# Interleaving each token tile's RMSNorm with the last two column chunks of a residual projection

**Profiler page.** One profiled execution on the slowest core, in us unless ns is written; L12 is line 12 of the kernel. 1 busy time (PEld: TensorE's weight loads), 2 busy tenths in 40 slices (PEclk: granted clock), 3 DMA queues, 4 the chain that ended last, 5 costly groups with the idle time before them and its releaser, 6 DMA issues.

```text
span 3068.0 us, 36877 instructions; the slowest of 8 cores (3047.1 to 3068.0 us)
## 1 busy us (share of the span) xinstructions
PE 2280.9 (74%) x14199; PEld 1229.0 (40%) x14408; DVE 928.8 (30%) x1482; ACT 497.3 (16%) x750; POOL 360.8 (12%) x349
## 2 busy tenths in 40 slices
PE   0492699468765949656444595998998989989985
PEld 0271257234432435322233343444544535445442
DVE  1304410445430130003400113333433333423426
ACT  1222211211110021111133202110101101101013
POOL 1101000000000020000133202110101101101000
PEclk9995799679987969877655597999999999999997
DMA  5441354814337424495499831673755745737544
GB/s 93 98 64 61 42 69 62 227 33 52 43 58 163 74 28 55 78 161 91 57 148 145 122 55 14 62 90 38 68 77 50 83 54 56 90 38 69 74 53 152
DMA packets 419320, 241.61 MB, mean 79 GB/s; under 512 B 228910, under 2 KB 411838, under 8 KB 414348
## 3 DMA queue, kind: packets, MB, share of 16 engines
q0 software_dynamic: 355408, 176.43, 47.1%
q1 hardware_dynamic: 63740, 62.81, 6.9%
HBM read 392.16 MB, written 23.45 MB: 135 GB/s over the span
## 4 chain that ended last, share of the span: by engine, by line
PE 65%; DVE 9%; DMA 9%; issue 6%; ACT 6%; POOL 3%; SPq 2%; DVEq 0%; ACTq 0%; POOLq 0%
PE psA L326 20%; PE psB L326 14%; PE psB L855 10%; PE psA L855 9%; PE psA L462 2%; PE psB L462 2%; ACT s_RA L1042 2%; SPq L97 2%; DMA s_ws<-w_out 1%; DMA s_RA<-cache_mem_k 1%; DMA s_ws<-w_xv 1%; DMA s_ws<-w_xk 1%; POOL s_xs L351 1%; DVE s_RA L376 1%; POOL s_RB L351 1%
## 5 line engine op out<-in xcount | busy, mean ns | idle before, releaser
L326 PE MATMUL psA<-s_RA,s_ws 128*128 128x512 bf16 (+3 forms) x4092 | 720.5, 335 | 36.2 <-ACT scr L417 14.1
L326 PEld LDWEIGHTS psA<-s_RA,s_ws 128*128 128x128 bf16 (+1 forms) x4176 | 362.9, 100 | 389.6 <-issue 78.4
L326 PE MATMUL psB<-s_RA,s_ws 128*128 128x512 bf16 (+1 forms) x2886 | 487.7, 325 | 3.2 <-ACT scr L417 0.2
L855 PE MATMUL psA<-s_ws,s_RB 128*128 128x512 bf16 x1339 | 324.4, 383 | 51.8 <-DMA s_ws<-w_out 49.1
L326 PEld LDWEIGHTS psB<-s_RA,s_ws 128*128 128x128 bf16 x2944 | 250.2, 98 | 233.5 <-issue 0.3
L855 PE MATMUL psB<-s_ws,s_RB 128*128 128x512 bf16 x1340 | 319.9, 379 | 8.9 <-DVE s_RB L1147 7.4
L855 PEld LDWEIGHTS psA<-s_ws,s_RB 128*128 128x128 bf16 x1368 | 134.1, 99 | 213.6 <-issue 58.3
L855 PEld LDWEIGHTS psB<-s_ws,s_RB 128*128 128x128 bf16 x1368 | 133.4, 98 | 170.2 <-issue 10.4
L861 DVE TENSOR_TENSOR s_RH<-psA,s_RH 128x512 f32<-128x512 f32 x144 | 99.4, 690 | 278.9 <-PE psA L855 277.5
L861 DVE TENSOR_TENSOR s_RH<-psB,s_RH 128x512 f32<-128x512 f32 x144 | 99.3, 689 | 171.6 <-PE psB L855 169.9
L1125 DVE TENSOR_SCALAR s_RB<-s_RB,s_ovm 128x64 f32<-128x64 f32 x44 | 11.2, 255 | 395.6 <-ACT s_RB L1124 395.6
(11 more groups left out here) (221 smaller groups left out, 2012.0 us busy)
## 6 DMA issues: line engine op xcount, KB each, us to landing
s_ws<-w_in POOLq DMA_DIRECT2D x30, 1024.0 KB, 9.1
s_ws<-w_ffn_gate POOLq DMA_DIRECT2D x44, 512.0 KB, 7.7
s_ws<-w_ffn_up POOLq DMA_DIRECT2D x44, 512.0 KB, 7.6
s_ws<-w_ffn_down POOLq DMA_DIRECT2D x20, 1024.0 KB, 9.6
s_RA<-cache_mem_k POOLq DMA_DIRECT2D x64, 256.0 KB, 8.9
s_RA<-cache_mem_v POOLq DMA_DIRECT2D x64, 256.0 KB, 8.0
s_RH<-x_all SPq DMA_DIRECT2D x9, 1024.0 KB, 17.4
y_all<-s_RH SPq DMA_DIRECT2D x9, 1024.0 KB, 4.5
```

Of the source, the lines that this page charges most:

```text
L326: last = pe.matmul(PSG[psg][0:ncol, a:b], lhsT=WS[slot][:, kc, j * 128:j * 128 + ncol], rhs=xT[:, kc, a:b], start=(kc == 0), stop=(kc == K ...
L855: last = pe.matmul(po, lhsT=aT[:, kc, t * 128:(t + 1) * 128], rhs=wv[:, kc, 0:512], start=(kc == 0), stop=(kc == nk - 1))
```

**Old kernel.**

- time, two runs: 3073.35 and 3259.55 us, median 3166.45 us
- time of the profiled execution: 3069.39 us
- its span, slowest core: 3068.0 us
- spans of the eight cores: 3047.1 to 3068.0 us
- TensorE matmul busy: 2280.9 us, 74%
- VectorE / ScalarE / GpSimd busy: 30% / 16% / 12%
- granted TensorE clock, 1040 to 1084 us (matmuls of the projection): 1.00
- granted TensorE clock, 1087 to 1138 us (norms): 0.51, TensorE busy 15.6 of 51 us
- DMA share, 1087 to 1138 us: 0.00

**Computes.**

```
h = h + a @ w_out                                   # 1152x2048 by 2048x2048
x = h * rsqrt(mean(h*h, axis=-1) + 1e-6) * norm_x   # needs all 2048 columns of a token
q = x @ w_xq
...
h = h + a2 @ w_xo
x = h * rsqrt(mean(h*h, axis=-1) + 1e-6) * norm_ffn
g, u = x @ w_ffn_gate, x @ w_ffn_up
```

**Patch.** For the projections by `w_out` and `w_xo`, the first two column chunks run as before. Then both remaining slabs are taken at once, and for each token tile chunk 2, chunk 3 and the tile's `norm_T` are emitted one after the other. While this runs, `slab_hold` keeps both slots from being given to later slabs; the prefetch of the next stage's weights follows the ninth norm. The nine `norm_T` calls after the projection are gone. The projections of the feed-forward block (`w_ffn_down`) are as before.

```diff
+    slab_hold = [None]
+
     def _free(slot):
         r = resident.get(slot)
+        if r is not None and slab_hold[0] is not None and r >= slab_hold[0]:
+            return False
         return r is None or r <= slab_state['used'] - 2
...
-    def lin_tm_residual(nslab, nk, aT, akeys, defer_last=False):
-        for c4 in range(4):
+    def lin_tm_residual(nslab, nk, aT, akeys, defer_last=False, after_tile=None):
+        n_plain = 4 if after_tile is None else 2
+        for c4 in range(n_plain):
...
             prefetch()
+        if after_tile is None:
+            return
+        slab_hold[0] = slab_state['used']
+        sls = [next_slab(), next_slab()]
+        views = [_wview(sl, nk) for sl in sls]
+        for t in range(9):
+            for c4 in (2, 3):
+                wv, wkeys = views[c4 - 2]
+                g, b = tm_slots[tm_ctr[0] % 6]
+                tm_ctr[0] += 1
+                po = PSG[g][:, b * 512:(b + 1) * 512]
+
+                def fn(t=t, po=po, wv=wv):
+                    last = None
+                    for kc in range(nk):
+                        last = pe.matmul(po, lhsT=aT[:, kc, t * 128:(t + 1) * 128], rhs=wv[:, kc, 0:512],
+                                         start=(kc == 0), stop=(kc == nk - 1))
+                    return last
+                S.op('pe', fn, reads=wkeys + akeys, writes=[('ps', g, b)])
+                S.op('dve', lambda t=t, c4=c4, po=po: dve.tensor_tensor(
+                    out=RH[:, t, c4 * 512:(c4 + 1) * 512], in0=po, in1=RH[:, t, c4 * 512:(c4 + 1) * 512], op=ALU.add),
+                    reads=[('ps', g, b), ('h', t)], writes=[('h', t)])
+            after_tile(t)
+        slab_hold[0] = None
+        prefetch()
...
-        lin_tm_residual(4, KC, RB, AK)
+        lin_tm_residual(4, KC, RB, AK, after_tile=(lambda t: norm_T(RH[:, t, :], [('h', t)], 128, 1, RA, t * 128, ('xT', t))) if stop >= 3 else None)
...
-        for t in range(9):
-            norm_T(RH[:, t, :], [('h', t)], 128, 1, RA, t * 128, ('xT', t))
         lin_fm_to(RB, AK, RA, xk)
...
-        lin_tm_residual(4, KC, RB, AK)
+        lin_tm_residual(4, KC, RB, AK, after_tile=(lambda t: norm_T(RH[:, t, :], [('h', t)], 128, 3, RA, t * 128, ('xT', t))) if stop >= 6 else None)
...
-        for t in range(9):
-            norm_T(RH[:, t, :], [('h', t)], 128, 3, RA, t * 128, ('xT', t))
```

More of the change, by code:

```diff
@@ L828, in build, with _wview @@
     tm_ctr = [0]
-    def lin_tm_residual(nslab, nk, aT, akeys, defer_last=False):
-        for c4 in range(4):
-            sl = next_slab()
[L833 to L838, removed]
+    def _wview(sl, nk):
+        if nk * 512 > 4096:
+            return WW[sl], [('ws', 2 * sl), ('ws', 2 * sl + 1)]
+        return WSF[sl][:, 0:nk * 512].rearrange("p (k n) -> p k n", k=nk), [('ws', sl)]
+    def lin_tm_residual(nslab, nk, aT, akeys, defer_last=False, after_tile=None):
+        n_plain = 4 if after_tile is None else 2
+        for c4 in range(n_plain):
+            sl = next_slab()
+            wv, wkeys = _wview(sl, nk)
             dl = defer_last and c4 == 0 and nk > 1
```

**Forecast.** Bound in turn by matmul groups (3.45 us) and nine norms (54.6 us a site). Norms 12, clock 4.5, weight waits 11 and 7 us: about 34 us a site, 69 us on 3069.4 us, giving 3138 us, range 3100 to 3185.

**Effect.** The edit cost 4.0% of the run time.

The changed kernel takes 3196.27 us in the median of its runs, the kernel before 3073.81 us; the ratio is 1.040, 95% interval 1.0365 to 1.0435: 4% slower, some 122 us. The forecast was 3138 us (3100 to 3185), slower: the direction holds, the size was put at little more than half, and the time lies above the range. Three of the ten runs of the kernel before, the 3259.55 us among them, and three of the eleven of the changed one ran at a lower granted clock on some of the cores and are left out of the ratio. The profiled execution took 3189.36 us.

A forecast was written before the change was run, and what follows sets the result against it.

The forecast's parts named there:

- The main cause: In the tile loop at both sites, TensorE waits for each norm before its transposes: 67 us for nine against 54.6, 12 more.
- the clock: After each idle stretch in the loop, transposes and first matmuls run at the low clock: 0.5 us a tile, 4.5 a site.
- The norm itself: Per tile in the loop: TensorE waits 5.5 us for add, square, root, reciprocal and scaling, then transposes 1.9 us; 7.4 us.
- The weights: Two new waits a site: 11 us for the fourth chunk's slab, 7 us for the next stage's first slab.
- The way to the other side: Not slower: weights land within what they must cover, clock stays high, leaving 2 times 12 us, 3093 us; within 2%: chance 0.34.
- Far slower: In the loop, the half clock would have to hold through the matmul groups too; no size given.

**Why the direction was right and the size wrong.**

**The main cause, foreseen.** Each tile's transposes were put into TensorE's stream ahead of the next tile's matmuls, and they need the result of add, square, root, reciprocal and scaling on three other engines. TensorE takes its instructions in order, so nothing covers that chain: it idles 6.2 us a tile. That the order in the stream is what counts was shown by moving only the transposes and the gain multiply one tile later, with every other instruction and every weight wait kept: the kernel went from 1.040 to 0.989 of the time before, and a tile from 17.0 to 7.8 us.

**The step that failed: the clock.** The forecast gave 0.5 us a tile to the first matmuls behind each wait, which run at the half clock (slow transposes were already in its 1.9 us). They measured 1.7 us a tile in the mean: the first matmul group of a tile took 5.2 us in the mean, and 5.4 to 5.6 us in nine of sixteen, for 3.45 us. Over eighteen tiles that is about 22 us more than forecast. The 0.5 us was read from one row, the first output group of the next projection on core 6 before the change, which lost only 0.1 us. The trace before had dearer restarts. The first two lines are of core 6, at the first site, the next two of core 7:

```profile
1138.65 8.11 PE L326 MATMUL psA<-s_RA,s_ws 128*128 128x512 bf16 x47 [0.22 <-issue]
1146.59 7.96 PE L326 MATMUL psB<-s_RA,s_ws 128*128 128x512 bf16 x47
...
1125.43 10.11 PE L326 MATMUL psA<-s_RA,s_ws 128*128 128x512 bf16 x48
1135.38 7.96 PE L326 MATMUL psB<-s_RA,s_ws 128*128 128x512 bf16 x48
```

From one output group to the next it is 7.94 us on core 6 and 9.95 us on core 7, where later groups need 7.80. Over the eight cores this restart cost 0.1 to 2.2 us at the first site and 1.1 to 2.8 us at the second, so the core that was read showed the cheapest of them.

The whole price of the clock, slow transposes included, is larger. With each gap filled by matmuls that nobody needs, the granted clock rose from 0.80 to 1.00, a tile fell from 16.6 us in the mean to 14.0 us, and the kernel from 1.040 to 1.022 of the time before, 45 us by the traces. The Trainium skill, "TensorE: Matmul & The Clock Gate", section "HAM oscillation — how this bites in real kernels", describes such a loop with waits for DMA in the place of waits for other engines: the matmuls behind each wait start slow, and the transition is paid in each turn. This trace agrees, with 0.80 granted in each tile's 17 us.

**The norm itself, 0.6 us a tile too low.** The forecast had 7.4 us a tile beside the matmuls: 5.5 us of waiting and 1.9 us of slow transposes. It measured 8.0 us: 6.3 us from the end of the second group to the transposes and 1.7 us of transposes. The forecast took square, root and reciprocal at 2.33 us, from the start of a square (1088.57) to the start of a scaling (1090.90). In the kernel before these belong to different tiles, as the order shows, in which the reciprocal runs ahead of the root:

```profile
1088.57 1.91 ACT L345 ACTIVATE s_xs<-s_RH 128x2048 bf16<-128x2048 f32 x1 [25.44 <-PE psD L370]
...
1090.52 0.15 DVE L349 RECIPROCAL s_stat<-s_stat 128x1 f32<-128x1 f32 x1
1090.66 0.20 ACT L347 ACTIVATE s_stat<-s_stat 128x1 f32<-128x1 f32 x1
```

Within one tile of the new loop the three take 2.86 us (1139.94 to 1142.80). This overlap is also why a norm cost only 6.1 us before: the next tile's square ran on ScalarE beside the present tile's gain multiplies on VectorE. With the gap filled and the clock at 1.00 the norm in the loop still takes 7.1 us (14.0 less 6.9). So even without the clock the loop gave the norms a dearer place, not a free one.

**The weights, right in kind and somewhat low.** The forecast was 11 us and 7 us a site, 36 us in all. With the norms taken out of the loop and only the holding of the slots and the late prefetch kept, the kernel took 1.016 of the time before, and the two sites 28 and 16 us more, 44 us. The waits for the fourth chunk's slab were 11.3 and 11.7 us, as said. The wait for the next stage's first slab at the first site was 13.2 us on the slowest core, not 7. Its GpSimd issued four 1024 KB loads of w_xq behind the last scaling, and the first landed 15.3 us after its issue. GpSimd's timeline of the changed kernel, on core 6 and then on core 7:

```profile
1176.85 1.98 POOL L355 TENSOR_SCALAR s_xs<-s_RH,s_stat 128x2048 bf16<-128x2048 f32 x1 [15.06 <-DVE s_stat L353]
1178.77 4.64 POOL L97 DMA_DIRECT2D s_ws<-w_xq  x4
...
1167.38 4.63 POOL L97 DMA_DIRECT2D s_ws<-w_xq  x4
```

The four loads in a row are not the reason: on cores 1, 2, 5 and 7 the same four were issued 10 to 12 us earlier in the core's own time, the first landed after 9.0 to 9.6 us, and the wait was 7.0 to 7.5 us, as forecast. What made it 13.8 to 15.3 us on the other four cores was not tried and stays open. Before the second site's next stage, with its 512 KB slabs, the wait was only 3.2 us.

**The sum.** By the traces of the slowest cores the kernel lost 120 us. The norms inside the loop cost 64 us of it (the two sites against those with the norms behind the loop), for a forecast of 33 us. About half of the 64 us are the slow first groups (1.7 us a tile, 31 us, for a forecast of 9), the other half the lost overlap (8.0 us of norm a tile against 6.2 behind the loop, 33 us, for a forecast of 24). The 40 to 45 us that the filled gap gave back are more than the 31, since it made the transposes fast too, which are slow behind the loop as well. The weights and the slow restarts behind them cost 44 us, for 36 us. The last 12 to 13 us lie in the attention over the cached memory, which no step of the forecast spoke of; its length also rose on some cores when nothing ahead of it was changed, so they are not shown to be an effect of the change. The ratios, with the wider noise of whole runs, split the loss in the same way: 0.024 of 0.040 for the norms in the loop and 0.016 for the weights.

**The way to the other side.** It was to be not slower if the weights landed in time and the clock stayed high, 3093 us. The clock at full rate alone gave 1.022; weights in time were not tried by themselves. Far slower, the text said, would need the half clock to hold through the matmul groups too; in most tiles it held through more than half of the first group, and without those 22 us the time would have been inside the range.

**What to carry to other kernels.**

Interleaving two stages gains only if each engine's own stream has independent work between an instruction and what it waits for: emit the part that waits one iteration later than the part that starts the chain. The Trainium skill, "Perfetto Trace Analysis", section "Optimization Strategy", says that interleaving regimes with different bottlenecks may help; here the same interleaving gave 1.040 with the transposes in place and 0.989 with them one tile later. When a loop makes TensorE wait in every turn, price the slow restart of every turn, from all the restarts that the trace shows on all cores and not from one row (here 0.1 to 2.8 us), and look at what the interleaved loop does to the buffers: two slabs in use at once leave none for the next load.

**What the runs showed of the hardware.**

Matmuls that nobody needs made the kernel faster: 26 of 512 columns in each gap of 6.2 us took the granted clock from 0.80 to 1.00 and some 45 us, about 1.5%, off the whole time. After a wait of 11 us or of 6 us the rows look alike: the sixteen matmuls behind it take 5.1 us (1035.69 to 1040.79 with the later transposes) and, behind 1.7 us of slow transposes, up to 5.6 us. The slow part is not a constant: between the tiles of one loop the first group took from 3.9 to 5.6 us. The first of four weight loads issued in a row landed after 9.0 to 9.6 us on four cores and after 13.8 to 15.3 us on the other four, with the same code; the runs don't show what makes the difference.
